# The expert output product in one f32 product instead of three split ones, for the first fourteen blocks of each expert layer

## Chip, cores and metric

The kernel runs on one core of a Trainium2 chip. The metric is the device time of one execution in microseconds (us). The kernel before took 1522.78 us, the median of two runs (1520.87 and 1524.68).

## The reference, cut to what matters

The reference is a decoder trunk of two residual layers over 512 tokens of width 1024. Each layer ends in a mixture of 16 experts, of which every token takes two:

```
for e in range(N_EXPERTS):                      # 16
    gu = t @ w_in[e]                            # (512, 1024) @ (1024, 768)
    act = silu(gu[:, :384]) * gu[:, 384:]
    y = y + gates[:, e:e + 1] * (act @ w_out[e])  # (384, 1024)
```

All of it is float32. The rest of a layer (attention or a gated MLP, cross attention, norms, the router) isn't touched by the change.

## The kernel before

`moe_experts` does the experts of one layer. The tokens of an expert are gathered into blocks of 128, one block for each expert, and further blocks for an expert with more than 128 tokens. `L` is 15: the blocks 0 to 14 are written out in a Python loop, and what is left (expert 15 and the overflow blocks) runs in a loop on the chip; with these inputs that loop has one turn. So each layer has 16 blocks, and the two layers 32.

A block goes through these steps, each on its engine, and the order on each engine is the order of the code:

- The loads: SP loads the expert's input matrix in four quarters (`load_in`, L2965) into a ring of six buffers (tiles e_room and w_stage). ScalarE's queue loads the output matrix, 384 x 1024 f32 or 1.5 MB (`load_out`, L2969), into one of two buffers `wo[0]` (part of e_room) and `wo[1]` (e_wo). It issues the load of block b + 2 right after it has read out block b.
- The tokens are gathered by GpSimd, turned by TensorE (`turn_tokens`, L3116, 8 transposes) and split into a high and a low part by ScalarE (L3227) and VectorE (L3311).
- The input matrix is split in the same way: ScalarE copies each quarter to `w.hi` (L2975, fp32r, a rounded form of f32), and VectorE subtracts it from the raw quarter to get `w.lo` (L2979).
- `product` (L3128, L3129): 48 matmuls of 384 columns in fp32r for each block, three terms (high x high, high x low, low x high) of 16. The first term of a quarter waits for `w.hi`, the second for `w.lo`.
- ScalarE's `silu` (L3230) and VectorE's `multiply` (L3319) give the activations `au` (tile e_act); TensorE turns them with 3 transposes (`turn_activations`, L3143).
- The output product. In blocks 0 to 13 the turned activations are split by ScalarE (L3236) and VectorE (L3323), and the output matrix by ScalarE (`split_out`, L3239, into `wo_hi`) and VectorE (`split_out`, L3328, into `wo_lo`). TensorE then makes the product in parts (`outputs_in_parts`, L3156): three parts of the contraction x three terms x two halves of the columns, 18 matmuls of 512 columns in fp32r. In block 14, and in the loop on the chip, the activations are copied whole (`copy_activations`, L3233), and the product is made of the raw f32 tiles (`outputs`, L3149): 6 matmuls of 512 columns in f32.
- The two halves of the result are read out of PSUM by ScalarE (L3248) and VectorE (L3331), and GpSimd scatters them to DRAM.

The work is staggered. TensorE's order in one turn of the loop over b is: the 48 matmuls of `product` for block b, the output product of block b - 1, the transposes of the tokens of block b + 2, a wait for `multiplied` of block b, and the 3 transposes of its activations. In blocks 3 to 6, 8, 10 and 11 VectorE has extra small work that lists the overflow blocks, queued at the end of its turn, and in block 10 TensorE has 17 small matmuls for that list (`overflow_ids`), between the output product and the transposes.

The tiles `wo_hi` and `wo_lo` are used once more at the end of a layer, to hold the last block's result.

Of the kernel before, what the change touches and what calls it, by code (L numbers as in the profile page):

```python
# [24 lines left out]
ACT = mybir.ActivationFunctionType  # L25
ALU = mybir.AluOpType
# [12 lines left out]
GC = 512  # L39
# [18 lines left out]
NE, NG, EPG, DE = 16, 4, 4, 384  # L58
# [2870 lines left out]
class Experts:  # L2929
# [3 lines left out]
    CI, CO, RING = 4, DE // P, 6  # L2933
# [54 lines left out]
def moe_experts(m, layer, w, slots, rt, h_dram, y_dram, combine, upcoming):  # L2988
# [5 lines left out]
    CI, CO, KC, OV = w.CI, w.CO, w.KC, rt.OV  # L2994
    meta, ix = rt.meta, rt.ix
    gate_ps, up_ps, turn_ps, act_ps, y_ps, ov_ps = m.psum[0], m.psum[1], m.psum[2:4], m.psum[4], m.psum[5:7], m.psum[7]
    with ExitStack() as t:
        wo = [w.wo0, m.sb(t, f"{nm}_wo1", [P, CO, D])]
# [32 lines left out]
        L = NE - 1  # L3031
# [10 lines left out]
        with nc.Block() as block:  # L3042
# [70 lines left out]
            def _(pe):  # L3113
# [32 lines left out]
                def outputs(j):  # L3146
                    for f in range(CO):
                        for n in range(2):
                            ins = pe.matmul(y_ps[n][:, :], auT[:, f, :], wo[j][:, f, n * GC:(n + 1) * GC], start=f == 0, stop=f == CO - 1)  # L3149
                    ins.then_inc(wo_used, 1)  # L3150

                def outputs_in_parts():
                    for f in range(CO):
                        for term, (x, wt) in enumerate(((auT_hi, wo_hi), (auT_hi, wo_lo), (auT_lo, wo_hi))):
                            for n in range(2):
                                ins = pe.matmul(y_ps[n][:, :], x[:, f, :], wt[:, f, n * GC:(n + 1) * GC],  # L3156
                                                start=f == 0 and term == 0, stop=f == CO - 1 and term == 2)
                    ins.then_inc(wo_used, 1)

                def outputs_of(b):  # L3160
                    pe.wait_ge(aT_out, b + 1)
                    if b < L - 1:
                        pe.wait_ge(wo_los, b + 1)
                    else:
                        pe.wait_ge(w.wo_in[b % 2], 16 * (b // 2 + 1))
                    if b:
                        pe.wait_ge(y_act, b)
                        pe.wait_ge(y_dve, b)
                    if b < L - 1:
                        outputs_in_parts()  # L3170
                    else:
                        outputs(b % 2)

                def turn_tokens_of(b):
                    pe.wait_ge(w.hx_in[b % 2], 16 * (b // 2 + 1))
# [46 lines left out]
            @block.scalar  # L3222
            def _(act):
                def keep_tokens(j, count):
                    for g in range(2):
                        act.wait_ge(h_turned, count + g + 1)
                        act.activation(hx_hi[j][:, 4 * g:4 * g + 4, :], turn_ps[g][:, :].rearrange("p (k t) -> p k t", k=4), ACT.Copy).then_inc(h_hi, 1)  # L3227

                def silu():
                    act.activation(sg[:, :], gate_ps[:, 0:DE], ACT.Silu).then_inc(silued, 1)  # L3230

                def copy_activations():
                    act.activation(auT[:, :, :], act_ps[:, 0:DE].rearrange("p (f t) -> p f t", f=CO), ACT.Copy).then_inc(aT_out, 1)  # L3233

                def keep_activations():
                    act.activation(auT_hi[:, :, :], act_ps[:, 0:DE].rearrange("p (f t) -> p f t", f=CO), ACT.Copy).then_inc(aT_hi, 1)  # L3236

                def split_out(j):
                    act.activation(wo_hi[:, :, :], wo[j][:, :, :], ACT.Copy).then_inc(wo_his, 1)  # L3239

                def split_out_of(b):
                    act.wait_ge(w.wo_in[b % 2], 16 * (b // 2 + 1))
                    if b:
                        act.wait_ge(wo_used, b)
                    split_out(b % 2)

                def finish(j):
                    act.activation(y[:, j, 0:GC], y_ps[0][:, :], ACT.Copy).then_inc(y_act, 1)  # L3248

                def finish_of(b):  # L3250
                    act.wait_ge(wo_used, b + 1)
                    if b >= 2:
                        act.wait_ge(stored[b % 2], 16 * (b // 2))
                    finish(b % 2)
                    if b + 2 < L:
                        act.wait_ge(wo_los, b + 1)
                        w.load_out(act, b + 2, wo[b % 2])

                keep_tokens(0, 0)
                for b in range(L):  # L3260
                    if b + 1 < L:
                        for q in range(CI - 1):
                            act.wait_ge(wi_used[q], b + 1)
                            w.split_hi(act, b + 1, q)
                            if b == 0 and q == 1:
                                keep_tokens(1, 2)
                                w.load_out(act, 1, wo[1])
                    act.wait_ge(wi_used[CI - 1], b + 1)
                    if b:
                        act.wait_ge(multiplied, b)  # L3270
                    silu()
                    if b + 1 < L:
                        w.split_hi(act, b + 1, CI - 1)
                    if b:
                        finish_of(b - 1)
                    if b + 2 < NE:
                        keep_tokens(b % 2, 2 * (b + 2))
                    act.wait_ge(a_turned, b + 1)
                    if b < L - 1:
                        keep_activations()  # L3280
                        split_out_of(b)
                    else:
                        copy_activations()
                with act.Fori(0, rest(act)) as i:
                    e = expert(act, i)
                    for q in range(CI):
                        act.wait_ge(wi_used[q], i + L)
                        act.wait_ge(w.wi_in[q], i * 16 + 16 * (BEFORE + 1))
                        act.activation(w.hi[q], w.raw[q][:, :, :], ACT.Copy).then_inc(w.wi_his[q], 1)
                    act.wait_ge(wo_used, i + L)  # L3290
                    act.wait_ge(stored[0], i * 16 + 16 * (NE // 2 - 1))
                    finish(0)
                    act.wait_ge(wo_los, L - 1)
                    act.dma_start(wo[1][:, :, :], w.w_out[bass.ds(e * DE, DE), :].rearrange("(p f) d -> p f d", p=P)).then_inc(w.wo_in[1], 16)
                    act.wait_ge(wi_used[CI - 1], i + NE)
                    silu()
                    keep_tokens(1, i * 2 + 2 * NE)
                    act.wait_ge(a_turned, i + NE)
                    copy_activations()
                n = rest(act)  # L3300
                if upcoming is not None:
                    m.split_hi(act, upcoming)
                act.wait_ge(wo_used, n + L)
                for g in range(2):
                    act.activation(y_hi[:, g * GC:(g + 1) * GC], y_ps[g][:, :], ACT.Copy).then_inc(last_hi, 1)

            @block.vector
            def _(dve):
# [8 lines left out]

                def multiply():
                    dve.tensor_tensor(au[:, :], up_ps[:, 0:DE], sg[:, :], ALU.mult).then_inc(multiplied, 1)  # L3319

                def keep_activations(count):
                    dve.wait_ge(aT_hi, count)
                    dve.tensor_tensor(auT_lo[:, :, :], act_ps[:, 0:DE].rearrange("p (f t) -> p f t", f=CO), auT_hi[:, :, :],  # L3323
                                      ALU.subtract).then_inc(aT_out, 1)

                def split_out(j, count):
                    dve.wait_ge(wo_his, count)
                    dve.tensor_tensor(wo_lo[:, :, :], wo[j][:, :, :], wo_hi[:, :, :], ALU.subtract).then_inc(wo_los, 1)  # L3328

                def finish(j):  # L3330
                    dve.tensor_copy(y[:, j, GC:D], y_ps[1][:, :]).then_inc(y_dve, 1)  # L3331
# [68 lines left out]
                for b in range(L):  # L3400
                    if b + 1 < L:
                        for q in range(CI - 1):
                            w.split_lo(dve, b + 1, q)
                            if b == 0 and q == 1:
                                keep_tokens(1, 2)
                    dve.wait_ge(silued, b + 1)
                    if b:
                        dve.wait_ge(a_turned, b)
                    multiply()
                    if b + 1 < L:  # L3410
                        w.split_lo(dve, b + 1, CI - 1)
                    if b:
                        finish_of(b - 1)
                    if b + 2 < NE:
                        keep_tokens(b % 2, 2 * (b + 2))
                    if b < L - 1:
                        keep_activations(b + 1)
                        split_out(b % 2, b + 1)
                    if b in overflow:
                        overflow[b]()  # L3420
                with dve.Fori(0, rest(dve)) as i:
# [117 lines left out]
```

## Time and profile before

| | |
|---|---|
| median of two runs | 1522.78 us |
| the profiled execution | 1523.74 us |
| its span in the profile | 1522.0 us |
| TensorE busy | 1438.1 us, 94% |
| VectorE busy | 1003.4 us, 66% |
| ScalarE busy | 780.7 us, 51% |
| granted clock, mean over the span | 0.977 |

The span is the time from the first to the last instruction of the profiled execution; 1.74 us of its time lie around it. Busy time is what an engine spent in instructions that compute. Matmuls overlap one another in the records (the next starts before the last has ended), so what a matmul costs is read from the distance between starts, not from its own duration.

### The profile page before, as it was taken

The page shows a single profiled execution, that of the slowest core. Times are in us where ns is not written, and L with a number is a line of the kernel's source. Part 1 is how long each engine was busy: PE and PEld are TensorE (multiplying, and loading weights), DVE is VectorE, ACT ScalarE, POOL GpSimd, SP SyncE. Part 2 cuts the span into 40 slices and gives each one's busy share as a digit, 9 for nine tenths or more (in the row PEclk, how much of TensorE's full clock was granted, in tenths as well). Part 3 has the DMA queues.
Part 4 walks back from the last instruction along what each step waited for, and adds up shares of the span by engine and source line. Part 5 has one row for each costly group of instructions (what it writes and reads, how often), then busy time and mean ns, then how long its engine had stood idle before and what let it go on. Part 6 is the DMA issues. An engine that isn't in the chain of part 4 may idle for free. (4 is left out here: it accounts for less than half of the span.)

```text
span 1522.0 us, 20056 instructions
## 1 busy us (share of the span) xinstructions
PE 1438.1 (94%) x7853; PEld 1211.8 (80%) x7853; DVE 1003.4 (66%) x1355; ACT 780.7 (51%) x1142; POOL 149.6 (10%) x160
## 2 busy tenths in 40 slices
PE   7999899999999896999997999999999997999996
PEld 6887767877788676999995788887888676999994
DVE  4474658686565547999986522555255547999977
ACT  4423556485344535787764325323153536778762
POOL 1000011200000002132111000000000002222111
PEclk9999899999999998999999999999999998999999
DMA  6723111024422274999987322312522274999975
GB/s 207 134 59 113 53 62 56 29 93 158 183 83 83 111 270 182 391 372 382 356 342 245 110 83 83 100 67 84 182 64 75 111 275 193 384 373 389 360 301 222
DMA packets 112881, 282.40 MB, mean 186 GB/s; under 512 B 41844, under 2 KB 44293, under 8 KB 108180
## 3 DMA queue, kind: packets, MB, share of 16 engines
q1 hardware_dynamic: 98962, 216.55, 40.2%
q10 hardware_dynamic: 4610, 48.24, 7.9%
q0 software_dynamic: 9216, 16.33, 2.9%
q8 instruction: 63, 1.03, 0.3%
q14 instruction: 30, 0.25, 0.0%
HBM read 265.75 MB, written 32.51 MB: 196 GB/s over the span
## 5 line engine op out<-in xcount | busy, mean ns | idle before, releaser
L185 DVE TENSOR_TENSOR w_lo<-w_stage,w_hi 128x2048 fp32r<-128x2048 f32 (+2 forms) x32 | 67.1, 2103 | 162.7 <-ACT w_hi L175 152.9
L175 ACT ACTIVATE w_hi<-w_stage 128x2048 fp32r<-128x2048 f32 (+2 forms) x34 | 60.3, 1775 | 212.5 <-PE bank L244 110.4
L200 DVE TENSOR_TENSOR w_lo<-w_stage,w_hi 128x2048 fp32r<-128x2048 f32 x42 | 96.1, 2288 | 49.2 <-ACT w_hi L194 24.4
L194 ACT ACTIVATE w_hi<-w_stage 128x2048 fp32r<-128x2048 f32 x40 | 76.7, 1916 | 82.7 <-PE bank L244 47.8
L3128 PE MATMUL bank<-e_wi_lo,e_hx_hi 128*128 128x384 f32 x256 | 85.8, 335 | 0.0
L3129 PE MATMUL bank<-e_wi_lo,e_hx_hi 128*128 128x384 f32 x256 | 85.7, 335 | 0.0
L2983 POOL DMA_INDIRECT e_tok<-moe_h,moe_slots x32 | 71.0, 2217 | 81.8 <-DVE moe_slots L2685 57.4
L2979 DVE TENSOR_TENSOR e_wi_lo<-e_room,w_hi 128x1536 fp32r<-128x1536 f32 x40 | 68.6, 1751 | 12.2 <-ACT w_hi L2975 12.0
L2979 DVE TENSOR_TENSOR e_wi_lo<-e_room,w_lo 128x1536 fp32r<-128x1536 f32 x40 | 70.0, 1750 | 1.8 <-ACT w_lo L2975 1.6
L2975 ACT ACTIVATE w_hi<-e_room 128x1536 fp32r<-128x1536 f32 x40 | 57.6, 1495 | 18.3 <-PE bank L244 18.3
L2975 ACT ACTIVATE w_lo<-e_room 128x1536 fp32r<-128x1536 f32 x40 | 59.5, 1487 | 5.4 <-PE bank L3129 5.4
L3074 POOL DMA_INDIRECT moe_y<-e_tok,moe_slots x28 | 28.0, 1001 | 303.5 <-DVE e_tok L3331 295.4
L3328 DVE TENSOR_TENSOR e_wo_lo<-e_room,e_wo_hi 128x3072 fp32r<-128x3072 f32 x14 | 47.1, 3365 | 12.3 <-ACT e_wo_hi L3239 9.3
L244 PE MATMUL bank<-w_hi,h_sg_hi 128*128 128x512 f32 x192 | 52.4, 395 | 1.1 <-ACT h_sg_hi L2490 0.8
L3311 DVE TENSOR_TENSOR e_hx_lo<-bank,e_hx_hi 128x512 fp32r<-128x512 f32 x68 | 43.7, 681 | 13.2 <-ACT e_hx_hi L3227 13.2
L3156 PE MATMUL bank<-e_wo_hi,e_actT_lo 128*128 128x512 f32 x168 | 52.3, 393 | 0.0
L3156 PE MATMUL bank<-e_wo_hi,e_actT_hi 128*128 128x512 f32 x168 | 52.2, 392 | 0.0
L244 PE MATMUL bank<-w_lo,h_sg_hi 128*128 128x512 f32 x192 | 51.5, 390 | 0.8 <-DVE w_lo L185 0.8
L3156 PE MATMUL bank<-e_wo_lo,e_actT_hi 128*128 128x512 f32 x168 | 52.0, 391 | 0.0
L244 PE MATMUL bank<-w_hi,h_sg_lo 128*128 128x512 f32 x192 | 51.5, 390 | 0.1
L3248 ACT ACTIVATE e_tok<-bank 128x512 f32<-128x512 f32 x30 | 17.9, 597 | 64.7 <-PE bank L3156 64.7
L998 ACT ACTIVATE prob<-bank,nmax 128x384 f32<-128x384 f32 (+3 forms) x64 | 32.4, 512 | 35.4 <-DVE nmax L1043 35.1
(581 smaller groups left out, 3917.2 us busy)
## 6 DMA issues: line engine op xcount, KB each, us to landing
e_room<-in_moe_w_in SPq DMA_DIRECT2D x88, 768.0 KB, 11.0
w_stage<-in_moe_w_in SPq DMA_DIRECT2D x40, 768.0 KB, 10.4
e_wo<-in_moe_w_out ACTq DMA_DIRECT2D x16, 1536.0 KB, 10.5
e_room<-in_moe_w_out ACTq DMA_DIRECT2D x14, 1536.0 KB, 10.9
w_stage<-in_x_wkv SPq DMA_DIRECT2D x16, 1024.0 KB, 5.1
w_stage<-in_sg_w_in SPq DMA_DIRECT2D x16, 1024.0 KB, 5.5
w_stage<-in_hyb_w_in SPq DMA_DIRECT2D x10, 1024.0 KB, 5.2
w_stage<-in_x_wq SPq DMA_DIRECT2D x8, 1024.0 KB, 5.0
```

The source lines that it names most:

```text
L175: act.activation(self.w_hi[h][:, :, :cols], self.stage[h][:, :, :cols], ACT.Copy)\
L185: dve.tensor_tensor(self.w_lo[h][:, :, :cols], self.stage[h][:, :, :cols], self.w_hi[h][:, :, :cols], ALU.subtract).then_inc(self.lo_done[ ...
L194: act.activation(self.w_hi[h][:, :, :cols], self.stage[h][:, :, :cols], ACT.Copy).then_inc(self.hi_done[h], 1)
L200: engine.tensor_tensor(self.w_lo[h][:, :, :cols], self.stage[h][:, :, :cols], self.w_hi[h][:, :, :cols], ALU.subtract).then_inc(self.lo_do ...
L244: ins = pe.matmul(banks[b][:, :cols], x_part[:, k, b * P:(b + 1) * P], w_part[:, kk, :cols], start=start, stop=stop)
L2975: act.activation(self.hi[q], self.raw[s % self.RING][:, :, :], ACT.Copy).then_inc(self.wi_his[q], 1)
L2979: dve.tensor_tensor(self.lo[q][:, :, :], self.raw[(self.CI * n + q) % self.RING][:, :, :], self.hi[q], ALU.subtract).then_inc(self.wi_los[ ...
L2983: pool.indirect_dma_start(out=self.tok[:, buf, :], out_offset=None, in_=h_dram, in_offset=bass.IndirectOffsetOnAxis(ap=index, axis=0), bou ...
L3128: pe.matmul(gate_ps[:, 0:DE], x[:, k, :], wt[q][:, kk, 0:DE], start=start, stop=stop)
L3129: ins = pe.matmul(up_ps[:, 0:DE], x[:, k, :], wt[q][:, kk, DE:2 * DE], start=start, stop=stop)
L3156: ins = pe.matmul(y_ps[n][:, :], x[:, f, :], wt[:, f, n * GC:(n + 1) * GC], start=f == 0 and term == 0, stop=f == CO - 1 and term == 2)
L3328: dve.tensor_tensor(wo_lo[:, :, :], wo[j][:, :, :], wo_hi[:, :, :], ALU.subtract).then_inc(wo_los, 1)
```

## The change

Every block now takes the path that block 14 and the loop on the chip took: the activations are copied whole, the output matrix is not split, and the product is `outputs`. TensorE's wait for `wo_los` is replaced by the wait for the load itself, and the two waits of ScalarE for `wo_los` ahead of a load into `wo` fall away.

```
                 def outputs_of(b):
                     pe.wait_ge(aT_out, b + 1)
-                    if b < L - 1:
-                        pe.wait_ge(wo_los, b + 1)
-                    else:
-                        pe.wait_ge(w.wo_in[b % 2], 16 * (b // 2 + 1))
+                    pe.wait_ge(w.wo_in[b % 2], 16 * (b // 2 + 1))
                     if b:
                         pe.wait_ge(y_act, b)
                         pe.wait_ge(y_dve, b)
-                    if b < L - 1:
-                        outputs_in_parts()
-                    else:
-                        outputs(b % 2)
+                    outputs(b % 2)
...
                     finish(b % 2)
                     if b + 2 < L:
-                        act.wait_ge(wo_los, b + 1)
                         w.load_out(act, b + 2, wo[b % 2])
...
                     act.wait_ge(a_turned, b + 1)
-                    if b < L - 1:
-                        keep_activations()
-                        split_out_of(b)
-                    else:
-                        copy_activations()
+                    copy_activations()
...
                     finish(0)
-                    act.wait_ge(wo_los, L - 1)
                     act.dma_start(wo[1][:, :, :], w.w_out[bass.ds(e * DE, DE), :].rearrange("(p f) d -> p f d", p=P)).then_inc(w.wo_in[1], 16)
...
                         keep_tokens(b % 2, 2 * (b + 2))
-                    if b < L - 1:
-                        keep_activations(b + 1)
-                        split_out(b % 2, b + 1)
                     if b in overflow:
                         overflow[b]()
```

The functions `outputs_in_parts`, `split_out` and `split_out_of`, and the `keep_activations` of both engines, are removed.

## Rows read from the trace of the kernel before

**Rows 1.** Busy time by engine in three windows: both stretches from first to last split product, one block

```profile
core 0: us, PE busy (x) PEld busy (x) DVE busy (x) ACT busy (x) POOL busy (x), PEclk, DMA share, GB/s
613.64:795.64 182.00, 180.96 (x1019) 170.08 (x1019) 171.99 (x167) 136.15 (x128) 40.65 (x24) 1.00 0.94 367
1296.41:1478.41 182.00, 180.96 (x1020) 170.08 (x1020) 172.01 (x167) 137.07 (x128) 40.62 (x24) 1.00 0.94 368
...
627.39:641.16 13.77, 13.77 (x78) 13.03 (x78) 12.78 (x11) 10.73 (x10) 2.04 (x2) 1.00 1.01 407
```

**Rows 2.** Timeline of TensorE over one block, its output product first

```profile
613.64 0.63 PE L3156 MATMUL bank<-e_wo_hi,e_actT_hi 128*128 128x512 f32 x2
...
617.31 0.62 PE L3156 MATMUL bank<-e_wo_hi,e_actT_lo 128*128 128x512 f32 x2
617.77 1.11 PE L3116 MATMUL bank<-ident,e_tok 128*128 128x128 f32 x8
618.72 0.52 PE L3143 MATMUL bank<-ident,e_act 128*128 128x128 f32 x3
618.99 0.42 PE L3128 MATMUL bank<-w_hi,e_hx_hi 128*128 128x384 f32 x1
...
627.39 0.63 PE L3156 MATMUL bank<-e_wo_hi,e_actT_hi 128*128 128x512 f32 x2
```

**Rows 3.** The f32 product of line L3149: counts, durations in ns (min/median/max) of all 24

```profile
L3149 PE MATMUL bank<-e_room,e_actT x24: 592/592/697, 801.0 to 1488.6; 128*128 128x512 f32 x24
```

**Rows 4.** Timeline of weight loads and matmuls around the first f32 product

```profile
801.00 5.42 PE L3149 MATMUL bank<-e_room,e_actT 128*128 128x512 f32 x12 [0.73 <-ACT e_actT L3233]
801.54 0.19 PEld L3149 LDWEIGHTS bank<-e_room,e_actT 128*128 128x128 f32 x1 [0.24 <-issue]
...
805.83 0.19 PEld L3128 LDWEIGHTS bank<-w_hi,e_hx_hi 128*128 128x128 f32 x1 [0.24 <-issue]
...
806.26 0.19 PEld L3129 LDWEIGHTS bank<-w_hi,e_hx_hi 128*128 128x128 f32 x1 [0.24 <-issue]
806.43 0.33 PE L3129 MATMUL bank<-w_hi,e_hx_hi 128*128 128x384 f32 x1
```

**Rows 5.** Counts and durations in ns of the split product and of both matrix splits

```profile
L3156 PE MATMUL bank<-e_wo_hi,e_actT_hi x168: 389/390/397, 613.6 to 1481.4; 128*128 128x512 f32 x168
L3239 ACT ACTIVATE e_wo_hi<-e_wo x14: 2764/2773/2812, 619.8 to 1470.8; 128x3072 fp32r<-128x3072 f32 x14
L3328 DVE TENSOR_TENSOR e_wo_lo<-e_wo,e_wo_hi x14: 3357/3358/3360, 622.6 to 1473.6; 128x3072 fp32r<-128x3072 f32 x14
```

**Rows 6.** Timeline of VectorE at the end of block 8 and in block 9

```profile
720.23 3.36 DVE L3328 TENSOR_TENSOR e_wo_lo<-e_room,e_wo_hi 128x3072 fp32r<-128x3072 f32 x1 [1.19 <-ACT e_wo_hi L3239]
723.51 1.39 DVE L3377 TENSOR_SCALAR e_ov_row1h<-rt_p_row,e_place 128x128 bf16<-128x128 bf16 x8
...
725.16 3.42 DVE L2979 TENSOR_TENSOR e_wi_lo<-w_stage,w_hi 128x1536 fp32r<-128x1536 f32 x2
728.50 1.75 DVE L2979 TENSOR_TENSOR e_wi_lo<-e_room,w_lo 128x1536 fp32r<-128x1536 f32 x1
730.16 0.55 DVE L3319 TENSOR_TENSOR e_act<-bank,e_silu 128x384 f32<-128x384 f32 x1
734.09 0.55 DVE L3323 TENSOR_TENSOR e_actT_lo<-bank,e_actT_hi 128x384 fp32r<-128x384 f32 x1
```

**Rows 7.** Timeline of TensorE in the same block, and the next split product's start

```profile
725.01 0.63 PE L3156 MATMUL bank<-e_wo_hi,e_actT_hi 128*128 128x512 f32 x2
...
729.14 1.11 PE L3116 MATMUL bank<-ident,e_tok 128*128 128x128 f32 x8
730.76 0.62 PE L3143 MATMUL bank<-ident,e_act 128*128 128x128 f32 x3 [0.51 <-DVE e_act L3319]
739.57 0.63 PE L3156 MATMUL bank<-e_wo_hi,e_actT_hi 128*128 128x512 f32 x2
```

**Rows 8.** Timeline of TensorE: the small matmuls of block 10, and the last split product

```profile
743.24 0.61 PE L3156 MATMUL bank<-e_wo_hi,e_actT_lo 128*128 128x512 f32 x2
...
744.32 1.20 PE L3116 MATMUL bank<-ident,e_tok 128*128 128x128 f32 x8
...
754.03 0.63 PE L3156 MATMUL bank<-e_wo_hi,e_actT_hi 128*128 128x512 f32 x2
```

**Rows 9.** Timeline of ScalarE's queue and ScalarE: the load that fetches the output matrix of block 8

```profile
701.33 0.34 ACTq L2969 DMA_DIRECT2D e_room<-in_moe_w_out  x1
...
717.39 2.81 ACT L3239 ACTIVATE e_wo_hi<-e_room 128x3072 fp32r<-128x3072 f32 x1
```

**Rows 10.** DMA issues of the page: KB each, median us from issue to landing

```profile
e_room<-in_moe_w_out ACTq DMA_DIRECT2D x14, 1536.0 KB, 10.9
```

More of the change, by code:

```diff
@@ L3150, in outputs @@
                     ins.then_inc(wo_used, 1)
[L3152 to L3158, printed above, removed]
                 def outputs_of(b):
                     pe.wait_ge(aT_out, b + 1)
-                    if b < L - 1:
-                        pe.wait_ge(wo_los, b + 1)
-                    else:
-                        pe.wait_ge(w.wo_in[b % 2], 16 * (b // 2 + 1))
+                    pe.wait_ge(w.wo_in[b % 2], 16 * (b // 2 + 1))
                     if b:
@@ L3233, in copy_activations @@
                     act.activation(auT[:, :, :], act_ps[:, 0:DE].rearrange("p (f t) -> p f t", f=CO), ACT.Copy).then_inc(aT_out, 1)
[L3235 to L3245, printed above, removed]
                 def finish(j):
@@ L3319, in multiply @@
                     dve.tensor_tensor(au[:, :], up_ps[:, 0:DE], sg[:, :], ALU.mult).then_inc(multiplied, 1)
[L3321 to L3328, printed above, removed]
                 def finish(j):
```

## The prediction, made before the changed kernel ran

> **What bounds the kernel now.** I read the busy time by windows first, then TensorE's timeline block by block, then VectorE's. From the first to the last split output product a layer takes 182.00 us, in both layers to the hundredth, and TensorE is busy for 180.96 of them at a granted clock of 1.00 (the full 2.4 GHz); in a quiet block it is busy for all 13.77 us [rows 1]. VectorE (172 of 182) and the DMA engines (share 0.94) come close behind it, which matters for the rivals. The reader should see in the timeline of one block that TensorE's instructions stand end to end: 18 matmuls of the output product from 613.64 to 617.77, 8 transposes to 618.72, 3 transposes to 618.99, then 48 matmuls until the next output product at 627.39 [rows 2]. So in this stage whatever lengthens TensorE's list lengthens the kernel, and time freed on VectorE or ScalarE is worth only what TensorE now loses by waiting for them.
>
> How much that is follows from the distances between the starts of successive split products. A quiet block takes 13.77 us, 13 of them 179.01 us; the layer needs 182.00, so 2.99 us are lost. One block shows how: the transposes of the tokens start at 729.14 and would be done 0.95 us later, as in rows 2, but the next three start at 730.76, after a wait for e_act; from 725.01 to 739.57 the block takes 14.56 us, 0.79 too many [rows 7]. VectorE was late with e_act (L3319), because behind its split of the output matrix (3.36 us from 720.23) it had the marks of the overflow blocks and then three quarters of the next input matrix, all ahead of it in its queue [rows 6]. Five blocks of a layer, each behind a turn with overflow work, lose time in this way (0.53, 0.21, 0.48, 0.79 and 0.31 us in the first layer, the largest of which is the one just read [rows 7]). The sixth long distance has another cause: the small matmuls of block 10 stand between 743.70 (743.24 and one pair of 0.46 us) and 744.32, and that block takes 14.46 us, 0.69 too many [rows 7, 8].
>
> **The change part by part.**
>
> *TensorE, removed and added.* Removed are 28 products in parts (168 x 3 records over 18 is 28) [rows 5], each 617.77 - 613.64 = 4.13 us, 0.2294 us a matmul [rows 2]. Added are 28 products in f32. One such product leaves 12 records: 24 records on this buffer belong to two products, one in each layer [rows 3], and two more products lie on the other. So an f32 matmul is two records. Their distance is read from the weight loads, each of which goes out when the matmul ahead of it starts: 801.54 for the third, 805.83 for the one after the twelfth, ten steps, 0.429 us each [rows 4]. Twelve steps are 5.148 us. I don't take 5.42, the busy time of the group: it holds the latency of the last matmul, during which the next already runs. The price per block is 5.148 - 4.13 = +1.018 us, and for 28 blocks **+28.5 us**, all on the path.
>
> *Leaving f32.* The first fp32r matmul behind an f32 product starts on its beat: the load of the second goes out at 806.26, 0.43 after the first's, and its matmul follows 0.17 later [rows 4]. I cost it at zero. *Entering f32* from a running stream of fp32r isn't shown: before both f32 products of each layer TensorE had waited for e_actT. The bounds are zero (the change from fp32r matmuls to f32 transposes at 617.77 costs nothing: 617.31 plus one pair of 0.46 [rows 2]) and the time by which an f32 matmul outlasts its step, 0.592 - 0.429 = 0.163 us [rows 3, 4], if the array had to run empty; it can't gain, since the full step is already counted. I take zero, since the change at 617.77 is the same one in kind.
>
> *VectorE, removed.* 28 x (3.36 + 0.55) us: both of its splits [rows 5, 6]. In a quiet block it is then busy for 12.78 - 3.91 = 8.9 us [rows 1] of the 14.8 that the block lasts. In the five late blocks e_act was late by less than 0.8 us, while the work taken from ahead of it is 3.9 us, and TensorE reaches the wait 1.02 us later too. So the whole loss goes: 2.99 - 0.69 = 2.30 us a layer, **-4.6 us** for two. What is late next is silu on ScalarE, which follows the last of the 48 matmuls and is covered by the output product. The bounds: 0, if something else makes e_act late, and -4.6; no row leaves room for more, since a quiet block has no idle time [rows 1].
>
> *The small matmuls of block 10* stay: their 0.69 us a layer is in both.
>
> *ScalarE, removed.* 28 copies of 2.77 us [rows 5]; keep_activations becomes a copy of the same size. TensorE waits for it in no quiet block, so nothing is gained.
>
> *The moved wait and the load.* TensorE now waits for the load of the output matrix in place of its low part. The load for a block is issued at 701.33, and ScalarE needed it at 717.39 [rows 9]; it lands 10.9 us after issue [rows 10]. TensorE will need it at the output product of that block, 725.01 [rows 7] and later still with longer blocks. The raw buffer is now free only after the product itself, but its next load was issued after that product already (701.33 lies behind the readout of the block that ends at about 701), so the issue doesn't move. Behind the waiting product stand only TensorE's own transposes and matmuls. Cost zero, as the slack is over 12 us.
>
> *Block 14 and the loop on the chip* ran in f32 before; the waits there keep their distances.
>
> The sum against the profiled execution: 1523.74 + 28.5 - 4.6 = 1547.6 us, 1.6% more. The median of the runs shown is 1.0 us below the profiled execution, so the time beside it is 1546.6; I say **1547 us**.
>
> **Rivals.**
>
> *Another price of an f32 matmul.* If an f32 matmul were four fp32r matmuls of 0.2294 us, a product would take 24 x 0.2294 = 5.51 us, 1.38 more than now; 28 x 1.38 = 38.6, less 4.6, gives 1557.7 for the profiled execution or about 1557 us, slower by over 2%. Against it speaks that four products in the trace show 0.429 for a record, which is 0.2145 for each pass if a record holds two. The Trainium skill says in its page FP8 and Floating Point Precision, section TensorE Precision Notes, that true FP32 takes four passes through the array; the trace agrees in kind but a pass comes cheaper here than an fp32r matmul. Chance 0.03.
>
> *Slower: the array runs empty at each change between fp32r and f32.* At 0.163 us a change and two new ones in each of 28 blocks it costs 9.1 us and gives 1556.7 against the profiled execution, about 1556 beside the median. It decides from 0.23 us a block on: that is (1553.2 - 1546.6) / 28. For it speaks that no entry into f32 matmuls from running work is in the trace; against it that leaving is free and that the f32 transposes enter free. Chance 0.05.
>
> *Not recovered.* VectorE's late e_act comes from the loads of the input quarters (DMA share up to 1.01 [rows 1]) and not from its queue. Then 1523.74 + 28.5 = 1552.2, about 1551 beside the median. Against it: in these blocks VectorE has no idle time ahead of e_act [rows 6]. Chance 0.08.
>
> *The DMA engines set the pace.* At 407 GB/s and a share of 1.01 in a quiet block [rows 1] the loads may be the true limit, with TensorE merely keeping up; then added matmul time falls into waits that were there. The time would be 1519 to 1524. Against it: TensorE has no idle time in such a block, and the distance is 13.77 in block after block. Chance 0.03. A gain of over 2% has no mechanism that I can price: the waits of TensorE in the two stretches are 6 us together.
>
> **How the numbers follow.** The forecast has 0.81: 1543 to 1551, by partial recovery and by the 2 us that the two runs lie from their middle. A measurement of this kernel can tell about 2% from no change; the upper line is 1553.2. The range goes to 1553, to take in the case without recovery, and to 1542 below; the other three cases, 0.11, stay outside. Slower by over 2% holds the price and the empty array, 0.08, and 0.01 from the edge of the unrecovered case: 0.09. Faster gets 0.01, and within 2% is left with 0.90.
>
> **What would show it.** Right: 12 records of L3149 a block, 0.429 us apart; the three transposes of e_act never after an idle time but in block 0; 192.9 us from the first to the last output product of the unrolled blocks before 14 (182.00 + 13 x 1.018 - 2.30); VectorE busy about 894 us (1003.4 - 28 x 3.91) and ScalarE about 703. Wrong in the sum: an idle step of TensorE ahead of L3149, a granted clock under 1.00 in the stretch, or another distance between records. The weakest term is the entry into f32.

## The result, and the profile after

The changed kernel took 1549.68 us (two runs, 1548.50 and 1550.86) against 1522.78 us: the ratio is 1.0168, with an interval of 1.0152 to 1.0185. It is slower, by less than 2%. In five more runs beside 15 of the kernel before it was 1548.67 against 1523.25, ratio 1.0169 (1.0155 to 1.0183). The profiled execution took 1548.5 us with a span of 1546.7.

The busy time by windows answers to [rows 1]. The columns are the window, its length, busy time (and instructions) of TensorE, its weight loads, VectorE, ScalarE and GpSimd, then the granted clock, the DMA share and GB/s. The windows run from the first to the last output product of blocks 0 to 13, and over one quiet block:

```profile
612.26:805.21 192.95, 192.95 (x942) 155.44 (x941) 126.13 (x139) 103.58 (x114) 24.59 (x24) 1.00 0.94 352
1307.71:1500.65 192.94, 192.94 (x941) 155.44 (x941) 126.03 (x139) 103.48 (x114) 24.42 (x24) 1.00 0.94 348
627.05:641.84 14.79, 14.79 (x73) 11.93 (x73) 9.48 (x9) 8.29 (x9) 2.03 (x2) 1.00 0.98 385
```

A stretch went from 182.00 to 192.95 us; TensorE is now busy in all of it, VectorE in 126 us where it was 172. The timeline of TensorE in a quiet block answers to [rows 2]:

```profile
626.88 0.33 PE L3129 MATMUL bank<-w_lo,e_hx_lo 128*128 128x384 f32 x1
627.05 5.31 PE L3149 MATMUL bank<-e_wo,e_actT 128*128 128x512 f32 x12
632.20 1.11 PE L3116 MATMUL bank<-ident,e_tok 128*128 128x128 f32 x8
633.14 0.51 PE L3143 MATMUL bank<-ident,e_act 128*128 128x128 f32 x3
```

The f32 product starts 0.17 us after the last fp32r matmul, on its beat, so the switch into it is free. The transposes follow 5.15 us after its start; they are f32 too, and the fp32r matmuls come behind them as before. A switch straight from the f32 product to fp32r stands only behind block 14, where it was free already [rows 4]. The block that ended late before, with a wait of 0.51 us for e_act [rows 7], has none; this is its timeline of TensorE:

```profile
730.55 5.31 PE L3149 MATMUL bank<-e_room,e_actT 128*128 128x512 f32 x12
735.70 1.11 PE L3116 MATMUL bank<-ident,e_tok 128*128 128x128 f32 x8
736.65 0.51 PE L3143 MATMUL bank<-ident,e_act 128*128 128x128 f32 x3
745.34 5.31 PE L3149 MATMUL bank<-e_wo,e_actT 128*128 128x512 f32 x12
```

It now takes 745.34 - 730.55 = 14.79 us, like any other. The small matmuls of block 10 still cost their 0.7 us (15.51 us for that block). VectorE is busy for 910.2 us in all (1003.4 before), ScalarE for 710.0 (780.7 before).

The span grew by 24.7 us. The stretches hold 10.95 + 10.94, the products of block 13 behind them 2 x 1.02, together 23.9. The other 0.8 is the sum of three differences outside: 1.4 less ahead of the first stretch (612.26 against 613.64), 0.7 more between the stretches, 1.4 more behind the second. Single profiles scatter by as much: over all eleven traces of this document, the first stretch starts anywhere from 612.1 to 614.6 us.

### The profile page after: what moved, and what is told of

Its sections match the earlier page's. It is cut to its first block and busy times, and to the rows that moved or that the text cites. A ratio compares the mean times of both kernels' runs of the same rounds, so it can differ in the third digit from the quotient of the medians.

```text
span 1546.7 us, 19610 instructions
## 1 busy us (share of the span) xinstructions
PE 1466.0 (95%) x7685; PEld 1182.4 (76%) x7685; DVE 910.2 (59%) x1299; ACT 710.0 (46%) x1114; POOL 116.0 (8%) x160
## 5 line engine op out<-in xcount | busy, mean ns | idle before, releaser
L3149 PE MATMUL bank<-e_wo,e_actT 128*128 128x512 f32 x192 | 85.1, 593 | 1.7 <-ACT e_actT L3219 1.7
L3149 PE MATMUL bank<-e_room,e_actT 128*128 128x512 f32 x192 | 85.2, 593 | 1.5 <-ACT e_actT L3219 1.5
L2979 DVE TENSOR_TENSOR e_wi_lo<-e_room,w_lo 128x1536 fp32r<-128x1536 f32 x40 | 70.3, 1757 | 10.5 <-ACT w_lo L2975 10.4
L3149 PEld LDWEIGHTS bank<-e_wo,e_actT 128*128 128x128 f32 x192 | 36.0, 190 | 40.3 <-issue 40.3
L3149 PEld LDWEIGHTS bank<-e_room,e_actT 128*128 128x128 f32 x192 | 36.0, 190 | 40.1 <-issue 38.3
L3116 PEld LDWEIGHTS bank<-ident,e_tok 128*128 128x128 f32 x272 | 38.5, 207 | 22.0 <-issue 11.3
L3116 PE MATMUL bank<-ident,e_tok 128*128 128x128 f32 x272 | 39.6, 291 | 10.6 <-PEq L2723 10.6
```

What stands on the lines that cost most here:

```text
L2979: dve.tensor_tensor(self.lo[q][:, :, :], self.raw[(self.CI * n + q) % self.RING][:, :, :], self.hi[q], ALU.subtract).then_inc(self.wi_los[ ...
L3116: ins = pe.transpose(turn_ps[k // 4][:, (k % 4) * P:(k % 4 + 1) * P], hx[:, j, k // KC * KC * P + k % KC:(k // KC + 1) * KC * P:KC], m.ide ...
```

## The experiments

**The changed kernel again** (no edit).

> The changed kernel itself, timed in more rounds beside the kernel before, as the measure for the others of this call. The sum of the rows gives 24 us more (28.5 for the f32 products, less 4.6 for VectorE's lateness); the first comparison gave 27 us with an interval of some 2.5 us to either side. Theory 1 (TensorE's list alone): 23 to 25 us. Rival (something outside the expert stretches also got later): 26 us or more, with the excess in the rows outside the stretches.

Measured: 25.4 us more by the medians, interval 23.6 to 27.9; both stretches are 192.95 us to the hundredth, and only blocks 0 and the loop on the chip wait for e_act. The stretches agree with the list of TensorE. The interval holds the 24 us of the sum, so the two of theory and rival aren't told apart by time; behind the second stretch this run too has 1.2 us more than the kernel before (1548.2 - 1502.41 - 1.02, against 43.59), so a small excess outside the stretches stays possible. It isn't a firm one: with 1.02 us a product of block 13 taken off, the time between the two stretches is 501.4 us in this run and 500.8 in the kernel before, but 499.0 in the next kernel, which has the same f32 products.

**All splits kept, product in f32.** The edit on the kernel before:

```
-                    if b < L - 1:
-                        outputs_in_parts()
-                    else:
-                        outputs(b % 2)
+                    outputs(b % 2)
...
-                    act.activation(auT_hi[:, :, :], ...).then_inc(aT_hi, 1)
+                    act.activation(auT[:, :, :], ...).then_inc(aT_hi, 1)
```

and VectorE's subtraction for auT_lo reads auT in place of auT_hi.

> The product of blocks 0 to 13 is made in f32, but ScalarE and VectorE still make all their splits, whose results nobody reads, and TensorE still waits for them. Theory 1 (the 4.6 us come back because TensorE's turn is 1.02 us longer than before, which alone lets VectorE catch up): the same time as the changed kernel within 1 us, and no wait of the transposes for e_act but in block 0. Rival (VectorE's freed 3.9 us a block are what brings them back): up to 4.6 us more than the changed kernel, with late e_act in the same five blocks of a layer.

Measured: 1546.62 us, ratio 1.0157 (1.0143 to 1.0171), and the windows of its two stretches:

```profile
614.38:807.33 192.95, 192.95 (x941) 155.45 (x941) 172.60 (x167) 135.37 (x128) 27.38 (x24) 1.00 0.92 347
1307.36:1500.31 192.95, 192.95 (x941) 155.45 (x941) 172.61 (x167) 135.40 (x128) 27.26 (x24) 1.00 0.92 348
```

VectorE is as busy as before the change (172.6 us), yet no block is late. So theory 1 holds: the 4.6 us come back because TensorE's turn is 1.02 us longer, and the removal of the splits adds nothing to that in the stretches. By the medians this kernel is 2.1 us below the changed one, twice the 1 us that theory 1 allowed. As the stretches are the same, it lies outside them, and the two intervals overlap.

**Parts, with the output matrix split once.** ScalarE and VectorE split it in block 0 alone; the loads stay, with waits of ScalarE that keep them in order:

```
-                        split_out_of(b)
+                        if b == 0:
+                            split_out_of(b)
...
-                        split_out(b % 2, b + 1)
+                        if b == 0:
+                            split_out(b % 2, b + 1)
```

Blocks 1 to 13 use expert 0's split output matrix in place of their own.

> The product stays in parts, but the output matrix is split for block 0 alone and blocks 1 to 13 read that split again (their own output matrices are loaded and left unused). TensorE's list is that of the kernel before, and ScalarE and VectorE are freed of 13 matrix splits a layer. Theory 1 (VectorE's queue makes e_act late): 4 to 5 us less than the kernel before, each stretch 179.7 us. Rival (the loads of the input quarters make it late): no change, 182.0 us.

Measured: 1521.28 us, ratio 0.9986 (0.9977 to 0.9995). Both stretches shrank as theory 1 says:

```profile
614.55:794.21 179.66, 179.66 (x1019) 169.67 (x1019) 134.80 (x154) 103.79 (x115) 24.38 (x24) 1.00 0.97 376
1296.42:1476.06 179.64, 179.64 (x1019) 169.65 (x1019) 134.69 (x154) 103.70 (x115) 24.23 (x24) 1.00 0.96 372
```

That is 2.34 and 2.36 us less, 4.7 in all, and the loads as the cause are out. So with TensorE's turn unchanged, taking away the two engines' splits of the output matrix is enough too; this run doesn't tell which engine's split it was. The whole kernel gained only 2.0 us (0.8 to 3.5 by the interval): some of the 4.7 was lost outside the stretches, and the time between them is 1.4 us longer in its profile (794.21 to 1296.42, against 795.64 to 1296.41). The cause of that was not tested.

**Two terms.** The third term (low activations times high weights) of the product in parts is left out in blocks 0 to 13:

```
-  for term, (x, wt) in enumerate(((auT_hi, wo_hi), (auT_hi, wo_lo), (auT_lo, wo_hi))):
+  for term, (x, wt) in enumerate(((auT_hi, wo_hi), (auT_hi, wo_lo))):
```

> The product of blocks 0 to 13 leaves out its third term (low activations times high weights); all splits are still made. TensorE's list is 6 x 0.2294 = 1.38 us a block shorter, 12.39 us in a quiet block. Theory 1 (nothing else stands close): 28 x 1.38 = 38.5 us less. Rival 1 (VectorE, busy 12.78 us in a quiet block, is next): at most 28 x 0.99 = 28 us less, and less than that by the overflow work, so 15 to 25 us. Rival 2 (the DMA engines, at a share of 1.01 in a quiet block, already set the pace): under 8 us less, with TensorE waiting for input quarters.

Measured: 1512.32 us, ratio 0.9929 (0.9914 to 0.9944), 10.9 us less, between the two rivals. Both stretches in the windows:

```profile
613.99:793.09 179.10, 165.26 (x941) 156.06 (x941) 172.77 (x167) 134.90 (x128) 40.78 (x24) 1.00 0.96 369
1292.35:1469.72 177.37, 166.53 (x942) 157.55 (x941) 172.35 (x167) 135.67 (x128) 51.46 (x24) 0.99 0.96 372
```

Of 38.5 us taken from TensorE's list, 28 don't come out. What stands in their place are late e_act: TensorE waits for it 12 times in the first layer, 14.9 us together and up to 2.5 at once, against 5 times and 2.2 us in the kernel before. So there the other engines stood right behind TensorE. Which of them was still open, but one sign was in this trace: ScalarE waits for input quarters for 34.4 us of the first stretch, and for 0.3 in the kernel before.

**ScalarE reads out both halves** (parts, all else as before). `finish` of VectorE goes, and ScalarE gets:

```
                     finish(b % 2)
+                    act.activation(y[:, b % 2, GC:D], y_ps[1][:, :], ACT.Copy).then_inc(y_dve, 1)
```

> The kernel before, with the split product in parts, where ScalarE reads out both halves of every output product of blocks 0 to 13 and VectorE none: 0.69 us a block leave VectorE and some 0.6 us come to ScalarE. Theory 1 (a late block needs only as much as it lacks, 0.2 to 0.8 us, from ahead of e_act in VectorE's queue): nearly all of the 2.3 us a layer come back, stretches of 179.7 to 180.3 us, 3.5 to 4.6 us less than the kernel before in the two stretches. Rival (the readout stands behind the work that makes e_act late and its removal comes too late, or ScalarE's longer turn delays the input splits): stretches of 181.5 us or more.

Measured: 1528.96 us, ratio 1.0034 (1.0021 to 1.0047), slower than before, and the stretches are 183.4 us, 1.4 longer. Theory 1 fell. The timeline of VectorE in the same block as in [rows 6] shows why:

```profile
720.78 3.36 DVE L3329 TENSOR_TENSOR e_wo_lo<-e_room,e_wo_hi 128x3072 fp32r<-128x3072 f32 x1 [1.78 <-ACT e_wo_hi L3239]
724.05 1.39 DVE L3378 TENSOR_SCALAR e_ov_row1h<-rt_p_row,e_place 128x128 bf16<-128x128 bf16 x8
...
730.71 0.55 DVE L3320 TENSOR_TENSOR e_act<-bank,e_silu 128x384 f32<-128x384 f32 x1
```

and ScalarE's, first in this kernel and then in the kernel before:

```profile
716.13 0.59 ACT L3255 ACTIVATE e_tok<-bank 128x512 f32<-128x512 f32 x1
716.61 1.10 ACT L3227 ACTIVATE e_hx_hi<-bank 128x512 fp32r<-128x512 f32 x2
717.57 0.52 ACT L3236 ACTIVATE e_actT_hi<-bank 128x384 fp32r<-128x384 f32 x1
717.94 2.81 ACT L3239 ACTIVATE e_wo_hi<-e_room 128x3072 fp32r<-128x3072 f32 x1
```

```profile
716.07 1.08 ACT L3227 ACTIVATE e_hx_hi<-bank 128x512 fp32r<-128x512 f32 x2
717.02 0.51 ACT L3236 ACTIVATE e_actT_hi<-bank 128x384 fp32r<-128x384 f32 x1
```

The readout puts ScalarE's split of the output matrix 0.55 us later (717.94 against 717.39 [rows 9]); VectorE's split starts 0.55 us later (720.78 against 720.23 [rows 6]), and e_act comes 0.55 us later (730.71 against 730.16). VectorE's freed time only made it wait longer for e_wo_hi, 1.78 us for 1.19. So in this block the late e_act is the end of a chain: ScalarE's split, VectorE's split, the overflow work, three quarters of the next input matrix. What stands on VectorE ahead of its split isn't on it.

**Half the columns** (the changed kernel, each matmul of 512 columns as two of 256):

```
-   ins = pe.matmul(y_ps[n][:, :], auT[:, f, :], wo[j][:, f, n * GC:(n + 1) * GC], start=f == 0, stop=f == CO - 1)
+   for h in range(2):
+       c0 = n * GC + h * (GC // 2)
+       ins = pe.matmul(y_ps[n][:, h * (GC // 2):(h + 1) * (GC // 2)], auT[:, f, :], wo[j][:, f, c0:c0 + GC // 2],
+                       start=f == 0 and h == 0, stop=f == CO - 1 and h == 1)
```

> The changed kernel with every f32 matmul of 512 columns cut into two of 256: 24 records a product in place of 12. Theory 1 (a record costs its columns, 0.8 ns each, and almost nothing fixed): 0.215 us a record, 5.16 us a product, the same time as the changed kernel within 1 us. Rival (part of the 0.429 us is fixed for each record, such as the weight load of 0.188 us): with a fixed part of 0.02 us a record 0.24 us a product and 6.7 us in all more; with more fixed, more.

Measured: 1548.42 us, ratio 1.0159 (1.0145 to 1.0174). The timeline of one product:

```profile
612.10 5.34 PE L3151 MATMUL bank<-e_room,e_actT 128*128 128x256 f32 x24
617.28 1.11 PE L3116 MATMUL bank<-ident,e_tok 128*128 128x128 f32 x8
```

5.18 us for 24 records, 0.216 each, against 0.429 for twice the columns. What is fixed is 2 x 0.216 - 0.429, about 0.003 us a record. Both stretches are 193.1 us, 0.2 more than in the changed kernel. An f32 record costs its columns, and theory 1 holds.

**Two terms with VectorE relieved.** The two-term product, ScalarE reads out both halves, and the low part of the activations isn't made (`keep_activations` of VectorE goes; ScalarE's counts `aT_out`).

> The two-term product (the third term, low activations times high weights, is left out), where VectorE makes neither the low part of the activations (0.55 us a block) nor a readout (0.69 us, which ScalarE takes over). TensorE's list is 12.39 us in a quiet block, VectorE's 12.78 - 1.24 = 11.5 us. Theory 1 (VectorE's queue is what held the two-term product back): TensorE is the bound again, 28 x 1.38 + 4.6 = 43 us less than the kernel before less what the overflow work still costs, so 34 to 43 us less, with quiet blocks of 12.39 us. Rival (the DMA engines, at a share of 0.96 there, are next): 11 to 25 us less, with VectorE and ScalarE waiting for input quarters.

Measured: 1514.28 us, ratio 0.9939 (0.9927 to 0.9951), 10.4 us less and no better than the first two-term kernel; stretches of 177.8 and 177.9 us. VectorE's load wasn't what held that kernel back: it waits for e_wo_hi for up to 2.0 us a block, and ScalarE waits for input quarters (18.6 us in eleven blocks). This is worse than the rival allowed, and it left two candidates: the chain of the two splits, and the loads.

**The overflow work ahead of VectorE's split** (parts; the kernel before with one order changed):

```
                         keep_activations(b + 1)
-                        split_out(b % 2, b + 1)
                     if b in overflow:
                         overflow[b]()
+                    if b < L - 1:
+                        split_out(b % 2, b + 1)
```

> The kernel before, where VectorE does the overflow work of a turn ahead of its split of the output matrix and not behind it. Theory 1 (the late e_act hangs on the chain from ScalarE's split of the output matrix to VectorE's split to the overflow work to three input quarters, and VectorE stands idle ahead of its split for 1.19 us in block 8): the overflow work falls into that idle time, e_act comes earlier by up to 1.19 us there, and most of the 2.3 us a layer come back: stretches of 179.7 to 180.7 us, 2.5 to 4.6 us less than the kernel before. Rival (the sum of VectorE's work is the limit in these blocks, whatever its order): stretches of 181.5 to 182 us.

Measured: 1519.57 us against 1523.81, ratio 0.9969 (0.9959 to 0.9980), 4.2 us less. It is faster than both kernels and computes all that they do. Both stretches, and VectorE's timeline in the block of [rows 6]:

```profile
612.21:791.87 179.66, 179.66 (x1020) 169.68 (x1020) 171.56 (x167) 135.54 (x128) 30.57 (x24) 1.00 0.95 372
1293.81:1473.47 179.66, 179.66 (x1019) 169.67 (x1019) 171.52 (x167) 135.44 (x128) 30.49 (x24) 1.00 0.96 369
```

```profile
716.47 1.62 DVE L3377 TENSOR_SCALAR e_ov_row1h<-rt_p_row,e_place 128x128 bf16<-128x128 bf16 x8
...
718.11 3.37 DVE L3328 TENSOR_TENSOR e_wo_lo<-e_room,e_wo_hi 128x3072 fp32r<-128x3072 f32 x1
721.38 3.44 DVE L2979 TENSOR_TENSOR e_wi_lo<-w_stage,w_hi 128x1536 fp32r<-128x1536 f32 x2
```

The marks run while ScalarE still splits, the split starts with no idle time ahead of it, and the input quarters follow at once. All of the 2.34 us a layer come back with VectorE as busy as ever (171.5 us). The chain is shown for the blocks where VectorE stands idle ahead of its split. These are four of the first layer's five late blocks in the kernel before (idle for 1.01, 0.50, 1.19 and 1.78 us). The fifth, late by only 0.21 us, has no such idle time, and it came back too.

**Two terms and one split** (the two-term edit on top of the kernel that splits the output matrix once; the third term is left out, and blocks 1 to 13 use expert 0's output matrix).

> The two-term product (the third term is left out), and the output matrix is split for block 0 alone, which blocks 1 to 13 read again. ScalarE and VectorE are freed of 2.77 and 3.36 us a block, TensorE's list is 12.39 us. Theory 1 (the chain of the two splits of the output matrix is what kept the two two-term kernels at 11 us less): TensorE is the bound again, stretches near 13 x 12.39 + 0.7 = 161.8 us, 40 us less than the kernel before in all. Rival (the loads: a layer's stretch moved 67.5 MB before, 182 us at 371 GB/s; at the highest rate seen in the trace, 409 GB/s, it takes 165 us, and ScalarE already waited for input quarters in the last of those kernels): stretches of 165 to 172 us, 20 to 34 us less, with ScalarE waiting for quarters in most blocks.

Measured: 1514.55 us, ratio 0.9942 (0.9921 to 0.9963), 9.3 us less, so neither forecast came true. The windows are the first four blocks or so, the rest of that stretch, and the other layer's stretch:

```profile
612.57:662.00 49.43, 48.44 (x277) 46.20 (x277) 41.19 (x48) 31.89 (x36) 9.78 (x8) 1.00 1.00 405
662.00:790.77 128.77, 117.50 (x666) 111.12 (x665) 90.17 (x107) 70.60 (x79) 18.30 (x16) 0.99 0.95 363
1291.12:1469.05 177.93, 165.97 (x941) 157.33 (x941) 131.31 (x154) 102.52 (x115) 29.07 (x24) 0.99 0.96 375
```

Blocks 1 to 3 take 12.4 us each, TensorE's list. From block 4 on they take 13.1 to 16.2 us, and the view of who waited for whom, for ScalarE from 662 us on, gives the reason:

```profile
ACT w_lo L2975 <- DMA e_room<-in_moe_w_in: 29.4, 12, 4.1
ACT w_lo L2975 <- DMA w_stage<-in_moe_w_in: 13.2, 6, 3.6
```

(total us, times, longest). ScalarE, with no output matrix to split, waits 43 us for input quarters; a load of one takes 15.7 us from issue to landing, where it took 11.0 before the change. The theory of the two splits fell as the cause for the two-term kernels: their stretches are 177.4 to 179.1 us with the splits and 178.2 and 177.9 without. Late input quarters are what holds this one back. Why they are late is not shown. At the 405 GB/s of the first window the 67 MB of a stretch (182 us at the 367 GB/s of [rows 1]; the expectation had 371) would take 165 us, as the rival said, but behind it the rate is only 363. SP waits for VectorE to free a buffer of the ring for 140.5 us of the first stretch, so the ring of six buffers, whose next load goes out only then, is a second candidate beside the DMA engines; a deeper ring was not tried.

## Why the prediction was right

**The price of the f32 product** was the term that decided, and it was read rightly: 12 records at 0.429 us, 5.15 us a product, +1.02 a block, found again in 28 blocks. The ten steps between weight loads gave it; the group's busy time of 5.42 would have given 36 us.

**Entering f32 is free**, which no row of the kernel before had shown. The rival of the empty array is out, and so is that of 0.2294 us a pass. Of the latter the Trainium skill (FP8 and Floating Point Precision, TensorE Precision Notes) states the four passes, which no run here shows as such; a row shows 0.429 us for a record, so if a record holds two, a pass costs 0.2145.

**The recovery** has the right size, 2.3 us a layer, by a reason that was right in part. The prediction named two things: 3.9 us taken from ahead of e_act, and TensorE's turn, 1.02 us longer. Each is enough alone: with all splits kept and the longer turn no block is late (192.95 us), and with the splits gone and the old turn none is either (179.66 and 179.64). What it had wrong is the path: it put the lateness down to VectorE's queue alone. Freeing 0.69 us of that queue ahead of the split gained nothing; the same edit put ScalarE's split 0.55 us later, and each stretch grew by 1.4 us. The chain starts with ScalarE's split. The sentence "VectorE has no idle time ahead of e_act", held against the unrecovered case, overlooked the 1.19 us for e_wo_hi in its own row [rows 6]. With that read, the order of two steps would have offered the gain that the variant with the overflow work ahead made.

**The busy times** named as signs were missed: VectorE has 910.2 us where about 894 was said, ScalarE 710.0 where 703 was. The removed instructions are gone (56 fewer on VectorE, 28 on ScalarE), but records of neighbours overlap and busy time counts the overlap once: the split of 3.36 us at 720.23 is followed by the next instruction at 723.51 [rows 6]. In a quiet block VectorE lost 12.78 - 9.48 = 3.30 us and not 3.91. For TensorE the prediction took the distance between starts and avoided this.

**The DMA engines set the pace**: rightly put low, since TensorE had no idle time, and the net 23.9 us of the sum came out in full in the stretches. But the two-term kernels show that the next bound, of whatever nature, was about 1% of the stretch away: 177.4 to 179.1 us against the 179.66 of TensorE's list without lateness, and 9 to 11 us gained of 38.5.

**The sum** was 1547.6 against the profiled execution's 1548.5, and 1547 for a median of 1549.7. The stretches hold what was forecast; the missing 0.9 us lies outside them. Part of it is the tail of the last layer. Its windows, from the first matmul that adds the last block on for about 6 us, are here for the kernel before:

```profile
1509.24:1515.00 5.76, 4.97 (x15) 3.66 (x15) 5.55 (x8) 0.00 (x0) 0.00 (x0) 0.72 0.33 132
```

and for the kernel after:

```profile
1533.42:1539.70 6.28, 5.95 (x14) 4.35 (x14) 5.76 (x8) 0.00 (x0) 0.00 (x0) 0.57 0.35 144
```

The mean granted clock of 0.57 in place of 0.72 is a longer time at 1.2 GHz ahead of the rise to 2.4, and costs 0.5 us. It doesn't go with the f32 product. Counted from the first of these matmuls, the kernel in parts whose ScalarE reads out both halves stood at 0.50 over 6.0 us and needed 13.30 us to the end, as the changed kernel did, while the f32 kernel with half the columns stood at 0.72 and needed 12.43, less than the kernel before with its 12.75. What puts the rise earlier or later was not tested, nor was the rest of the excess.

## What to carry to other kernels

Where one engine's instructions stand end to end, price an edit by the distance between starts on that engine and give freed time elsewhere no value beyond the waits that are in the trace; here 28 ScalarE splits and 28 VectorE splits less bought nothing that a longer matmul phase hadn't already bought. Don't add up record durations to forecast a busy time, since neighbours overlap. A wait that ends a chain over two engines isn't shortened by unloading one of them ahead of the point where it waits for the other: follow the chain, and put small independent work into the idle time in front of the link, which here gave 4.2 us by the order of two calls. Before shortening the busiest engine, see how close the next ones stand: 38.5 us off TensorE's list gave 11.

## What the runs showed of the hardware

An f32 matmul with 512 columns costs 0.858 us (two records of 0.429), one in fp32r 0.2294 us, both at a granted clock of 1.00. So here f32 is 3.74 times as dear and not 4, and three fp32r terms are 20% cheaper than one f32 product (4.13 against 5.15 us).

Set against one cycle a column, fp32r carries the surcharge at 2.4 GHz: 0.2294 us for 512 columns, where 512 cycles are 0.213, and 0.173 for 384, where they are 0.160 (27 steps between starts in the quiet block of the kernel after, from 637.16 to 641.84). An f32 record measures 0.216 us for 256 columns and 0.429 for 512, which is two cycles a column (0.213 and 0.427) and 0.002 to 0.003 us over. I had not expected the surcharge to lie on fp32r alone. It isn't there at 1.2 GHz. In the tail of the kernel before, fp32r matmuls of 512 columns run on both sides of the rise of the clock:

```profile
1509.80 0.63 PE L1770 MATMUL bank<-e_wo_lo,e_wo_hi 128*128 128x512 f32 x1
...
1511.94 0.63 PE L1770 MATMUL bank<-e_wo_hi 128*128 128x512 f32 x1
...
1512.90 0.39 PE L1770 MATMUL bank<-e_wo_lo,e_wo_hi 128*128 128x512 f32 x1
...
1513.81 0.39 PE L1770 MATMUL bank<-e_wo_lo,e_wo_hi 128*128 128x512 f32 x1
```

The five steps from 1509.80 to 1511.94, at a granted clock of 0.50, are 0.428 us each, where 512 cycles at 1.2 GHz are 0.427. The four from 1512.90 to 1513.81, at 1.00, are 0.2275 each.
